# Reordering the first mixer of a two-layer trunk: a projection unit between the last stick-breaking head's score passes, the first band head's scores behind the second pass

**Profiler page.** How to read it: one execution, slowest core, us unless ns; L and a number is a source line. 1 busy time by engine, 2 the same in 40 slices (tenths; PEclk the granted TensorE clock), 3 DMA queues, 4 the chain that set the end, 5 groups by cost and what they waited for, 6 DMA issues and landing times.

```text
span 1384.4 us, 17294 instructions
## 1 busy us (share of the span) xinstructions
PE 1329.0 (96%) x6220; PEld 1085.0 (78%) x6220; DVE 812.9 (59%) x1198; ACT 556.0 (40%) x837; POOL 47.3 (3%) x93
## 2 busy tenths in 40 slices
PE   4799997899999999999999999999999999999998
PEld 4677776686888888888878888887778888888785
DVE  6565356666666656545678777775775554552323
ACT  5455464424333333212255555553343333332213
POOL 1000000000000000000100000000000000000000
PEclk8899998999999999999989999999999999999999
DMA  9333432052554454464822222223523333332232
GB/s 360 117 110 89 122 111 73 1 158 86 151 148 141 149 153 136 138 194 147 266 78 68 70 76 76 62 62 102 173 76 106 91 94 103 91 99 99 80 102 76
DMA packets 189268, 160.37 MB, mean 116 GB/s; under 512 B 4960, under 2 KB 164921, under 8 KB 189219
## 3 DMA queue, kind: packets, MB, share of 16 engines
q1 hardware_dynamic: 177008, 116.41, 28.0%
q0 software_dynamic: 11936, 43.14, 10.0%
q10 hardware_dynamic: 274, 0.16, 0.0%
HBM read 157.59 MB, written 2.10 MB: 115 GB/s over the span
## 4 chain that ended last, share of the span: by engine, by line
PE 89%; DVE 5%; ACT 3%; DMA 2%; SPq 1%; issue 1%; DVEq 0%; ACTq 0%
PE proj L1451 61%; PE z L1451 22%; PE obank L1451 3%; PE misc L1451 2%; DMA w_raw<-ab_w_in 2%; SPq L450 1%; ACT w_hi L567 0%; DVE soft L1087 0%; DVE normed L957 0%; PE z L1888 0%; DVE hT_lo L963 0%; ACT q_sb L664 0%; DVE w_lo L924 0%; DVE hT_lo L1070 0%; PE z L1623 0%
## 5 line engine op out<-in xcount | busy, mean ns | idle before, releaser
L1451 PE MATMUL proj<-hT_hi,w_hi 128*128 128x512 f32 x1136 | 452.6, 398 | 10.9 <-DVE hT_lo L1070 4.7
L924 DVE TENSOR_TENSOR w_lo<-w_raw,w_hi 128x1024 fp32r<-128x1024 f32 x192 | 235.0, 1224 | 360.8 <-ACT w_hi L567 360.8
L1451 PE MATMUL proj<-hT_hi,w_lo 128*128 128x512 f32 x1136 | 444.8, 392 | 0.0
L1451 PE MATMUL proj<-hT_lo,w_hi 128*128 128x512 f32 x1136 | 444.5, 391 | 0.0
L567 ACT ACTIVATE w_hi<-w_raw 128x1024 fp32r<-128x1024 f32 x192 | 203.4, 1060 | 472.2 <-PE proj L1451 281.6
L1451 PEld LDWEIGHTS proj<-hT_hi,w_hi 128*128 128x128 f32 x1136 | 214.6, 189 | 65.1 <-issue 13.1
L1451 PEld LDWEIGHTS proj<-hT_hi,w_lo 128*128 128x128 f32 x1136 | 214.5, 189 | 45.7
L1451 PEld LDWEIGHTS proj<-hT_lo,w_hi 128*128 128x128 f32 x1136 | 214.8, 189 | 44.5 <-issue 1.7
L1451 PE MATMUL z<-gated_hi,w_hi 128*128 (+1 forms) x264 | 105.5, 400 | 0.1
L1451 PE MATMUL z<-gated_hi,w_lo 128*128 (+1 forms) x264 | 103.4, 392 | 0.0
L1451 PE MATMUL z<-gated_lo,w_hi 128*128 (+1 forms) x264 | 103.0, 390 | 0.0
(11 more groups left out here) (274 smaller groups left out, 1550.9 us busy)
## 6 DMA issues: line engine op xcount, KB each, us to landing
ada_raw<-ada_w POOLq DMA_DIRECT2D x80, 512.0 KB, 4.3
w_raw<-ffn_w_gate SPq DMA_DIRECT2D x44, 512.0 KB, 3.8
w_raw<-ffn_w_up SPq DMA_DIRECT2D x44, 512.0 KB, 4.0
w_raw<-ffn_w_down SPq DMA_DIRECT2D x44, 512.0 KB, 3.8
w_raw<-hg_w_in SPq DMA_DIRECT2D x32, 512.0 KB, 4.0
w_raw<-ab_w_in SPq DMA_DIRECT2D x18, 512.0 KB, 4.5
ada_first<-ada_w SPq DMA_DIRECT2D x7, 1024.0 KB, 17.2
w_raw<-ab_w_out SPq DMA_DIRECT2D x8, 512.0 KB, 4.7
```

Source lines behind the costliest of these rows:

```text
L924: nc.vector.tensor_tensor(w_lo[:, slot, :], w_raw[:, slot, :], w_hi[:, slot, :].bitcast(F32), ALU.subtract).then_inc(lo_done, 1)
L1451: return nc.tensor.matmul(dst, weights_ap, moving, start=start, stop=stop, skip_group_check=True)
```

**Old kernel.**

| | before |
|---|---|
| time, median of 3 (lowest to highest) | 1386.04 us (1385.17 to 1388.1) |
| profiled execution: time, span | 1386.23 us, 1384.4 us |
| busy PE, DVE, ACT | 1329.0, 812.9, 556.0 us (96%, 59%, 40%) |
| chain that ended last | PE 89%, DVE 5%, ACT 3%, DMA 2% |
| VectorE: one modulation block, mean | 1.28 us |
| first band head: four maxima on DVE; exponentials on ACT; scaling on DVE | 1.67 us; 1.9 us; 1.07 us |

**Computes.**

```python
proj = h @ w_in                                   # 1024 -> 2304: 18 column blocks of 128
sq, sk, sv, wq, wk, wv = split(proj)              # 4, 4, 4, 4, 1, 1 blocks
# stick-breaking, per head:
z = q @ k.T * 64 ** -0.5                          # strictly causal
log_keep = where(strict, log_sigmoid(-z), 0)
later = reverse_cumsum(log_keep) - log_keep
o_sb = where(strict, exp(log_sigmoid(z) + later), 0) @ v
# band heads: softmax(q k + bias, with a sink) v in a window of two chunks
o = concat(o_sb, o_sw) @ w_out
# modulation, per layer: six vectors of silu(c) @ ada_w + ada_b
```

**Patch.** Head 2 loses the unit that stood between its passes `B` and `C`; each later query unit of the band heads moves one place on, so that the last one (`WQ + 3`) stands between `A` and `B` of head 7. `L` moves from before `B` of head 7 to behind it. Of the last head's three modulation blocks on VectorE two are done at the end of `A`, ahead of the unit's evacuation, and one in `L`; before, all three were in `L`.

```diff
-    ("u", SV + 1), ("A", 2), ("u", WQ), ("T", 1), ("B", 2), ("u", WQ + 1), ("C", 2),
+    ("u", SV + 1), ("A", 2), ("u", WQ), ("T", 1), ("B", 2), ("C", 2),
     ("A", 3), ("u", SQ + 2), ("B", 3), ("u", SK + 2), ("C", 3),
-    ("u", SV + 2), ("A", 4), ("u", WQ + 2), ("T", 2), ("B", 4), ("u", SQ + 3), ("C", 4),
+    ("u", SV + 2), ("A", 4), ("u", WQ + 1), ("T", 2), ("B", 4), ("u", SQ + 3), ("C", 4),
     ("A", 5), ("u", SK + 3), ("B", 5), ("u", SV + 3), ("C", 5),
-    ("A", 6), ("u", WQ + 3), ("T", 3), ("B", 6), ("C", 6), ("A", 7), ("L", 0), ("B", 7), ("C", 7),
+    ("A", 6), ("u", WQ + 2), ("T", 3), ("B", 6), ("C", 6), ("A", 7), ("u", WQ + 3), ("B", 7), ("L", 0), ("C", 7),
...
-                    if b < SB_HEADS - 1:
-                        ada_blocks(HEAD_BLOCKS[b])
+                    ada_blocks(HEAD_BLOCKS[b] - (b == SB_HEADS - 1))
...
                 elif kind == "L":
                     window_max(0)
                     ada_blocks(1)
                     window_norm(0)
-                    ada_blocks(HEAD_BLOCKS[SB_HEADS - 1] - 1)
```

**Predicted.** TensorE bounds up to head 6, the softplus and softmax chain on ScalarE and VectorE in head 7. About 4.8 us off less 1.5 to 2.9 us back, likeliest 2.6 us net: 1383.4 us, range 1381.6 to 1385.6 us.

**Effect.** Change in run time: -0.19%.

| | before | after |
|---|---|---|
| time, median (lowest to highest), 9 runs each | 1386.04 us (1384.58 to 1388.1) | 1383.47 us (1382.03 to 1384.77) |
| ratio after to before, 95% interval | | 0.9981 (0.9973 to 0.9990) |
| profiled execution: time, span | 1386.23, 1384.4 us | 1382.03, 1380.2 us |
| busy PE | 1329.0 us | 1323.2 us |

The change takes 2.57 us off the median, just under 0.2%. The two profiled executions differ by more, 4.2 us of span, and the traces say why. In the chain of waits (start, us, engine, tile, instructions) the second pass of head 2 (the last thing ahead of the change's first effect), the score pass of head 7, and the output projection (the first thing behind the change's last effect) stand in the kernel before at

The account below looks back on a forecast made before the run.

Parts of the forecast that it names:

- What the move takes off: Head 7: starts a 5.53 us unit earlier, less 0.69 us of new idling in head 2, so about 4.8 us earlier.
- What comes back up to the second band head's transposes: First band head's scores wait for VectorE to free the unit's banks; 1.5 to 2.9 us of the 4.8 us returns.
- The pipeline behind is unchanged: From the second band head's transposes on: the work takes as long as before, adding nothing to the sum.
- The way to a slower time: Head 2's idling lowers the clock (some 5 us), head 7's second pass stays slow (2 us): 1390.4 us; slower 0.08.

**Why the prediction was right in its sum and off in two steps.**

The prediction was a gain of 2.6 us, 1383.4 us; measured were 1383.47 us, and 2.67 us in the stretch that the change touches. That it agrees to a tenth is luck: two of its terms missed in opposite directions, and the median of the kernel before itself was 1386.04 us in 9 runs and 1385.4 us in 31 later ones.

**The main cause: one projection unit of 5.53 us was taken from a stretch where TensorE had no gap and put into head 7, where TensorE waited for the softplus.** The wait of 3.24 us there is gone, and the second pass behind it takes 2.93 instead of 4.60 us, at a granted clock of 1.00 (206 to 212 us) instead of 0.72 (212 to 218 us in the kernel before). With the units alone put back, the softplus wait reopened to 5.21 us, the stretch went from 155.44 to 158.54 us (158.11 us in the kernel before), and the kernel took 1386.94 us: the gain was gone. For this gain the scores of the first band head must stand behind the second pass, because they wait for the bank that the unit fills: with the scores put ahead of the pass again the kernel took 1386.58 us, and TensorE waited 5.48 us for that bank with the pass behind it.

**What the move takes off: right.** Predicted was that head 7 begins 4.8 us earlier (a unit less 0.69 us of new idle time in head 2). From head 2's second pass to head 7's score pass the trace shows 89.19 us before (116.13 to 205.32) and 84.49 us after (117.10 to 201.59): 4.70 us. The wait in head 2 was 0.69 us.

**What comes back up to the second band head's transposes: over-sized.** The first band head's scores now wait until VectorE has emptied the unit's banks, so the prediction let 1.5 to 2.9 us of the 4.8 us come back, 2.2 us in the middle. The 1.4 us between the two ends are the price of a lowered clock for the first scores after some 3 us of idling. Measured were 1.18 us (4.70 us off at head 7, 3.52 us left at the transposes, 115.08 less 111.56 us from head 2's second pass). To compare single times, those of the kernel after are moved on by 3.73 us, by which its head 7 began earlier in its trace. The chain of VectorE was as told: the banks came free at 215.21 us, moved on 218.94 us, against 219.3 us predicted. The second band head's maxima started at 222.86 us, moved on 226.6 us, against 227 to 228.5 us. The mis-sized term is the clock: after 2.71 us of waiting the scores and head 7's values ran at full clock (2.18 and 2.37 us, at a granted clock of 1.00), so the 0.7 us of it in the middle of the range did not come; the rest of the miss, some 0.3 us, is about the 0.36 us by which the banks came free earlier. The lowered clock was possible all the same: with 14 unused matmuls added further on, the scores took 3.5 us behind a wait of 2.72 us. Windows of before, then of after (length, busy us of PE, weight load, DVE, ACT and POOL with instructions, granted clock, DMA share, GB/s):

```profile
212.00:218.00 6.00, 4.60 (x20) 3.93 (x20) 5.53 (x12) 3.06 (x11) 0.04 (x1) 0.72 0.00 0
218.00:224.00 6.00, 4.11 (x11) 2.20 (x12) 4.05 (x9) 1.84 (x7) 1.54 (x3) 0.76 0.54 166
```

```profile
212.00:218.00 6.00, 3.29 (x16) 2.11 (x15) 4.28 (x8) 0.60 (x1) 1.06 (x2) 1.00 0.68 217
218.00:224.00 6.00, 6.00 (x31) 4.57 (x30) 4.90 (x14) 2.01 (x9) 0.53 (x1) 1.00 0.47 133
...
230.00:236.00 6.00, 6.00 (x29) 5.09 (x29) 2.73 (x9) 0.61 (x2) 0.00 (x0) 0.67 0.01 3
```

**"The pipeline behind is unchanged" (the other band heads up to the output projection): wrong in the trace.** From the second band head's transposes to the output projection the kernel took 43.03 us before and 43.88 us after, 0.85 us more. The wait ahead of the transposes had grown from 2.53 to 4.03 us, and what follows it ran longer at the lower clock (0.67 in the last window above; the transposes and the values behind them, 4.3 us before and 4.9 us after). That this is the clock, and not VectorE's or ScalarE's order, is shown by the run in which 14 unused matmuls filled the gap: 0.98 and 1.74 us for the two, and 41.32 us to the output projection. The length of the wait does not settle it: with the units put back where they were, the wait was 4.03 us too, and the kernel took 42.98 us to the output projection. So whether the 0.85 us comes with the change in every execution is open. The two misses, 1.0 us too much (against the middle of the range) and 0.85 us too little, nearly cancel; that the sum fits so well is luck.

**Two modulation blocks on VectorE ahead of the emptying of the unit's banks** are worth almost nothing: with the two blocks behind the first band head's softmax again the kernel took 1383.66 us (stretch 155.66 instead of 155.44 us). From the softplus to the second band head's transposes VectorE is what TensorE waits for, and its work is the same in either order.

**The way to a slower time** that the prediction named, 1390.4 us if the new idle time in head 2 lowered the clock, did not come: head 2's values took 2.37 us, and the granted clock was 1.00 from 118 to 126 us.

**What to carry to other kernels.**

A filler unit is worth its length only in a stretch where the matmul engine truly waits; compare the wait that it fills with the one that it opens where it came from (here 5.21 us, measured with the unit put back, against 0.69 us), and look at which later work needs the buffer that the filler takes. When one elementwise engine bounds a stretch, reordering its work only changes which wait of the matmul engine is seen; what is left to try is some matmul work in that wait, to hold the clock: here 14 unused matmuls shortened the stretch from 155.44 to 154.20 us, though the medians (1383.47 and 1382.56 us) do not separate the two kernels. Of two single traces, compare the stretch that the change touches first: here the spans differed by 4.2 us, of which 2.67 us were the change.

**What the runs showed of the hardware.**

Equal waits of TensorE do not end at an equal clock. After a wait of 2.53 us the second band head's transposes took 1.67 us in the kernel before and 0.98 us in the kernel with the scores ahead of the pass again, at a granted clock of 0.72 and 1.00 in the 6 us around them; and after 2.7 us the first band head's scores took 2.2 us in the kernel after and 3.5 us in the kernel with the filled gap, whose programs are the same up to there. Nor did a longer wait always cost more: with the units put back the same transposes took 1.51 us after a wait of 4.03 us, against the 1.67 us after 2.53 us in the kernel before. The Trainium skill, page "TensorE: Matmul & The Clock Gate", section "What's actually happening", says that the clock is 1.2 or 2.4 GHz by how busy TensorE has been recently, and that the point of the change varies from run to run; the traces agree, with 1.67 and 0.98 us for the same seven transposes and 2.2 and 3.5 us for the same scores. So a step of a sum that prices the clock behind a wait of 2.5 to 3 us is a range with both ends, not a number. In layer 1, where both programs do the same work, such a difference of the clock was worth 2.50 us between the two profiled executions.
